# Hybrid decoder layer on eight cores: first tiles scaled and transposed by halves, later tiles requested behind the second weight group, 256-column products, the memory norm's weights loaded

## The edit

The memory norm's weights are no longer spread by four matmuls and four copies; they are loaded to all partitions (1 MB) ahead of the first `mem` tile. VectorE scales each tile in two halves, and a half can be transposed as soon as it is scaled. Tiles 4 to 7 are requested only after both halves of weight group 1 have landed, and weight groups 3 and on only after tile 7 has. The six 512-column products of groups 0, 1 and 2 on tiles 0 to 3 come first; those on tiles 4 to 7 are split in two of 256 columns (`qc` 3 and 4), so that each needs two tiles. ScalarE calls a Sqrt before the first tile arrives. The copies of tiles 0 to 3 are shared out between ScalarE and VectorE in another way.

```diff
-            grow = [at("grow_1", [128, D], F32, A_XP), at("mgrow_1", [128, D], F32, A_V + 8256)]
+            grow = at("grow_1", [128, D], F32, A_XP)
             def on_scalar(t, half):
-                return t % 2 == 0 or (t, half) == (3, 1)
+                return (t, half) in ((1, 1), (2, 0), (2, 1)) if t < 4 else t % 2 == 0
...
-            oslots += [("N", 0), ("N", 1), ("N", 2), ("N", 3), ("T", 0), ("T", 1), ("T", 2), ("T", 3), ("N", 4), ("N", 5)]
-            put("b", 0, 0, 0)
-            oslots += [("T", 4), ("N", 6)]
-            put("b", 0, 1, 0)
-            oslots += [("T", 5), ("N", 7)]
-            put("a", 1, 0, 0)
-            oslots += [("T", 6)]
-            put("a", 1, 1, 0)
-            oslots += [("T", 7), ("N", 8)]
-            put("b", 0, 0, 1)
...
+            def tboth(t):
+                return [("T", t, 0), ("T", t, 1)]
+
+            oslots += [("N", 0), ("T", 0, 0), ("N", 1), ("T", 0, 1), ("N", 2), ("T", 1, 0), ("N", 3), ("T", 1, 1), *tboth(2), *tboth(3)]
+            for t in range(2):
+                put("b", 0, t, 0)
+            oslots += [("N", 4), ("N", 5)]
+            for t in range(2):
+                put("a", 1, t, 0)
+            put("b", 2, 0, 0)
+            oslots += tboth(4)
+            oslots += [("N", 6)]
+            put("b", 2, 1, 0)
+            oslots += tboth(5)
+            oslots += [("N", 7)]
+            for wi, kind in ((0, "b"), (1, "a")):
+                put(kind, wi, 0, 3)
+                put(kind, wi, 1, 3)
+                if wi == 0:
+                    oslots += tboth(6)
+            put("b", 2, 0, 3)
+            oslots += tboth(7)
+            oslots += [("N", 8)]
+            put("b", 2, 1, 3)
+            put("b", 0, 0, 4)
+            put("b", 0, 1, 4)
+            oslots += [("N", 9)]
+            put("a", 1, 0, 4)
+            put("a", 1, 1, 4)
+            oslots += tboth(8)
+            put("b", 2, 0, 4)
+            oslots += tboth(9)
+            put("b", 2, 1, 4)
...
+            def span(qc):
+                return {0: (0, 512), 1: (512, 1024), 3: (512, 768), 4: (768, 1024)}[qc]
...
             def p2_sync(e):
                 for t in range(NTL):
                     if t >= 4:
-                        e.wait_ge(s_h, t - 3)
+                        e.wait_ge(s_h, 2 * (t - 3))
                     if t == 0:
-                        e.dma_start(out=grow[0][0:1, :], in_=g_rep_d[0:1, :]).then_inc(d_grep, 16)
-                        e.dma_start(out=grow[1][0:1, :], in_=mg_rep_d[0:1, :]).then_inc(d_mg, 16)
+                        e.dma_start(out=grow[0:1, :], in_=g_rep_d[0:1, :]).then_inc(d_grep, 16)
+                    if t == 4:
+                        e.wait_ge(d_wb[1][0], 16)
+                        e.wait_ge(d_wb[1][1], 16)
+                    if t == 10:
+                        e.dma_start(out=mg_rep[:], in_=mg_rep_d).then_inc(d_mg, 16)
...
             def p2_gpsimd(e):
-                for wi in range(1, 5):
-                    load(wi)
-                e.wait_ge(s_h, 10)
-                for wi in range(5, 20):
+                load(1)
+                load(2)
+                e.wait_ge(d_xb[3], 32)
+                for wi in range(3, 20):
+                    if wi == 5:
+                        e.wait_ge(s_h, 20)
                     load(wi)
...
             def p2_tensor(e):
-                for b in range(2):
-                    e.wait_ge((d_grep, d_mg)[b], 16)
-                    for n in range(4):
-                        if b == 1:
-                            e.wait_ge(s_gbe, n + 1)
-                        e.matmul(out=pmo[n][:], lhsT=ones_f[0:1, :], rhs=grow[b][0:1, n * 512:(n + 1) * 512], start=True, stop=True).then_inc(s_gbm, 1)
+                e.wait_ge(d_grep, 16)
+                for n in range(4):
+                    e.matmul(out=pmo[n][:], lhsT=ones_f[0:1, :], rhs=grow[0:1, n * 512:(n + 1) * 512], start=True, stop=True).then_inc(s_gbm, 1)
...
-                        if kind == "b" and qc < 2:
-                            e.wait_ge(*tr_evac(4 * qc + 2, 1))
-                            e.wait_ge(*tr_evac(4 * qc + 3, 0))
+                        if kind == "b" and qc == 0:
+                            e.wait_ge(*tr_evac(2, 0))
+                            e.wait_ge(*tr_evac(3, 0))
+                        if kind == "b" and qc in (3, 4):
+                            e.wait_ge(*tr_evac(2 * qc - 2, 1))
+                            e.wait_ge(*tr_evac(2 * qc - 1, 1))
...
             def p2_scalar(e):
                 e.wait_ge(s_cst, 3)
+                e.activation(out=cst[:, 3:4], in_=cst[:, 1:2], func=AF.Sqrt, bias=cst[:, 0:1], scale=1.0)
...
             def p2_vector(e):
-                        e.scalar_tensor_tensor(out=h_[:], in0=x_[:], scalar=s_[:, 2:3], in1=(g_rep if t < 10 else mg_rep)[:],
-                                               op0=ALU.mult, op1=ALU.mult).then_inc(s_h, 1)
-                        if t < 2:
-                            spread(1, 2 * t)
-                            spread(1, 2 * t + 1)
+                        if t >= 10:
+                            e.wait_ge(d_mg, 16)
+                        for half in range(2):
+                            sl = slice(half * 1024, (half + 1) * 1024)
+                            e.scalar_tensor_tensor(out=h_[:, sl], in0=x_[:, sl], scalar=s_[:, 2:3], in1=(g_rep if t < 10 else mg_rep)[:, sl],
+                                                   op0=ALU.mult, op1=ALU.mult).then_inc(s_h, 1)
```

More of the change, by code:

```diff
@@ L395, in put_group @@
                             put(kind, wi, ct, qc)
-            oslots += [("N", 0), ("N", 1), ("N", 2), ("N", 3), ("T", 0), ("T", 1), ("T", 2), ("T", 3), ("N", 4), ("N", 5)]
-            put("b", 0, 0, 0)
-            oslots += [("T", 4), ("N", 6)]
-            put("b", 0, 1, 0)
-            oslots += [("T", 5), ("N", 7)]
-            put("a", 1, 0, 0)
-            oslots += [("T", 6)]
-            put("a", 1, 1, 0)
-            oslots += [("T", 7), ("N", 8)]
-            put("b", 0, 0, 1)
-            oslots += [("N", 9)]
[L411 to L417, removed]
+            def tboth(t):
[23 more added lines that the diff above has]
+            put("b", 0, 1, 4)
+            oslots += [("N", 9)]
+            put("a", 1, 0, 4)
[4 more added lines that the diff above has]
+            put("b", 2, 1, 4)
             for t in range(2):
@@ L421, in build_nc @@
                 put("a", 1, t, 2)
-            put("b", 2, 1, 0)
             oslots += [("CV", 0, 6)]
-            put("b", 2, 1, 1)
-            put("b", 2, 0, 2)
-            put("b", 2, 1, 2)
+            for t in range(2):
+                put("b", 2, t, 2)
             fv, fs = 0, 0
@@ L435, in build_nc @@
                         fv += 1
-            oslots += [("T", 10), ("T", 11), ("CV", 16, 110)]
+            oslots += [*tboth(10), *tboth(11), ("CV", 16, 110)]
             for wi in range(4, 16):
@@ L514, in nev, with sigmoids_of @@
                 return ev_of[nacc(kind) - 1]
+            def span(qc):
+                return {0: (0, 512), 1: (512, 1024), 3: (512, 768), 4: (768, 1024)}[qc]
             def udst(ct, qc):
-                return uext[:, ct, 4 * qc:4 * qc + 4, 32:160] if qc < 2 else uext[:, ct, :, 0:32]
+                if qc == 2:
+                    return uext[:, ct, :, 0:32]
+                lo, hi = span(qc)
+                return uext[:, ct, lo // 128:hi // 128, 32:160]
             def usrc(pm_, qc):
-                return pm_[:, 0:512].rearrange("p (j t) -> p j t", t=128) if qc < 2 else pm_[:, 0:256].rearrange("p (j t) -> p j t", t=32)
+                if qc == 2:
+                    return pm_[:, 0:256].rearrange("p (j t) -> p j t", t=32)
+                lo, hi = span(qc)
+                return pm_[:, 0:hi - lo].rearrange("p (j t) -> p j t", t=128)
+            def sigmoids_of(gi, t, qc):
+                return max(m for m, a in enumerate(accs) if a[0] == "b" and a[2:4] == (gi, t) and (a[4] == qc or qc == 1 and a[4] in (3, 4)))
             KROW = [0, 1, 2, 3, 4, 5, 6, 7, 8, 9, 14, 15, 10, 11, 12, 13]
@@ L606, in p2_tensor @@
                 e.wait_ge(s_cst, 1)
-                for b in range(2):
-                    e.wait_ge((d_grep, d_mg)[b], 16)
-                    for n in range(4):
-                        if b == 1:
-                            e.wait_ge(s_gbe, n + 1)
-                        e.matmul(out=pmo[n][:], lhsT=ones_f[0:1, :], rhs=grow[b][0:1, n * 512:(n + 1) * 512], start=True, stop=True).then_inc(s_gbm, 1)
+                e.wait_ge(d_grep, 16)
+                for n in range(4):
+                    e.matmul(out=pmo[n][:], lhsT=ones_f[0:1, :], rhs=grow[0:1, n * 512:(n + 1) * 512], start=True, stop=True).then_inc(s_gbm, 1)
                 for slot in oslots:
                     if slot[0] == "T":
-                        t = slot[1]
-                        if t == 0:
+                        _, t, half = slot
+                        if (t, half) == (0, 0):
                             e.wait_ge(d_ident, 16)
```

(56 more changed lines are left out.)

## What the kernel has to compute

```python
h = rmsnorm(x, norm_g)                       # x (8192, 2048) f32
cv_a, cv_b, cv_gate, fq, fk, fv, f_logit, fox_gate, mq, mem_gate = split(h @ w_in)
u = causal_depthwise_conv(cv_a * sigmoid(cv_b), conv_w, conv_b)        # 512 channels, k = 31
y_conv = (silu(layernorm(u)) @ w_conv_pw) * silu(cv_gate)
y_fox = fox_attention(fq, fk, fv, log_sigmoid(f_logit + b_f)) * silu(fox_gate)   # 8 heads, causal
mk, mv = split(rmsnorm(mem, mem_norm_g) @ w_mem_kv)                     # mem (256, 2048)
y_mem = memory_attention(mq, mk, mv) * silu(mem_gate)                   # 4 heads
return rmsnorm(x + concat(y_conv, y_fox, y_mem) @ w_out, final_g)
```

## Where the time went without the edit

| | us |
|---|---|
| median of 3 runs | 1633.56 |
| lowest, highest | 1632.27, 1665.12 |
| slowest core of the profiled execution (its own time, the span) | 1631.7 |
| fastest core of that execution | 1621.4 |
| TensorE matmul busy | 1601.3 (98%) |
| VectorE busy | 760.2 (47%) |
| ScalarE busy | 935.4 (57%) |

### Profiler output for the unedited kernel

The page is one execution under the profiler, slowest core; times in us unless marked ns, Lnnn a source line. Parts: engine busy times, 40 slices in busy tenths (PEclk is TensorE's granted clock), DMA queues, the critical chain, the costliest instruction groups (busy, mean ns, idle before and its releaser), DMA issues.

```text
span 1631.7 us, 33033 instructions; the slowest of 8 cores (1621.4 to 1631.7 us)
## 1 busy us (share of the span) xinstructions
PE 1601.3 (98%) x10984; PEld 968.8 (59%) x10984; DVE 760.2 (47%) x1825; ACT 935.4 (57%) x1862; POOL 65.1 (4%) x101
## 2 busy tenths in 40 slices
PE   7999999999999999999999999999999999999997
PEld 4565884455656565656565656656565665665443
DVE  5399997522434343334333434343343343343444
ACT  6543343624868686868686867666464654622432
POOL 1001100120000000000000000000000000001000
PEclk9999999999999999999999999999999999999999
DMA  9999965685605060606061524425062351739442
GB/s 244 224 180 210 200 158 91 146 204 138 141 10 134 14 149 14 143 14 149 21 150 22 142 43 114 68 95 130 27 162 47 109 129 44 143 55 210 172 150 83
DMA packets 51572, 190.89 MB, mean 117 GB/s; under 512 B 8018, under 2 KB 12754, under 8 KB 44114
## 3 DMA queue, kind: packets, MB, share of 16 engines
q0 software_dynamic: 13792, 65.54, 25.4%
q1 hardware_dynamic: 33028, 118.51, 23.4%
q10 hardware_dynamic: 4592, 4.72, 0.9%
HBM read 241.70 MB, written 12.58 MB: 156 GB/s over the span
## 4 chain that ended last, share of the span: by engine, by line
PE 86%; DMA 9%; ACT 2%; issue 2%; DVE 1%; POOL 0%; SPq 0%; ACTq 0%; DVEq 0%; POOLq 0%
PE pm L1110 25%; PE pm L1096 23%; PE pmm L712 8%; PE pO L1144 8%; PE pS L1131 7%; PE pm L1162 6%; PE pmm L706 5%; DMA xp<-x_all 4%; DMA wv<-w_out 2%; DMA wb<-w_pack 2%; DMA xp<-w_in 1%; PE pmm L715 1%; DMA xb<-x_own 1%; ACT P L1228 1%; ACT xp L266 1%
## 5 line engine op out<-in xcount | busy, mean ns | idle before, releaser
L1096 PE MATMUL pm<-wv,xT 128*128 128x384 bf16 (+1 forms) x3072 | 515.5, 309 | 0.0
L1110 PE MATMUL pm<-xT,wk 128*128 128x512 bf16 x2048 | 505.8, 379 | 0.0
L1225 ACT ACTIVATE P<-pS,bdg,rstd 128x128 bf16<-128x128 f32 x512 | 233.3, 456 | 279.3 <-PE pS L1131 194.8
L1096 PEld LDWEIGHTS pm<-wv,xT 128*128 128x128 bf16 x3072 | 285.6, 98 | 116.9
L1110 PEld LDWEIGHTS pm<-xT,wk 128*128 128x128 bf16 x2048 | 184.6, 98 | 148.4
L1228 ACT ACTIVATE P<-pS,bnd,rstd 128x384 bf16<-128x384 f32 (+2 forms) x448 | 264.6, 591 | 0.0
L1144 PEld LDWEIGHTS pO<-V,P 128*128 128x128 bf16 x2304 | 189.2, 98 | 121.6 <-issue 7.4
L1144 PE MATMUL pO<-V,P 128*128 128x129 bf16 x2304 | 256.7, 221 | 1.0 <-DVE P L1323 0.7
L1131 PE MATMUL pS<-qT,KT 128*128 128x384 bf16 (+3 forms) x768 | 250.2, 326 | 4.7 <-ACT P L1228 3.9
L1231 ACT ACTIVATE P<-pS,bnd,rstd 128x384 bf16<-128x384 f32 (+2 forms) x256 | 170.0, 672 | 90.4 <-PE pS L1131 78.6
L1262 DVE CAST KT<-pm 128x512 bf16<-128x512 f32 x128 | 88.5, 691 | 234.8 <-PE pm L1110 234.7
(11 more groups left out here) (151 smaller groups left out, 890.0 us busy)
## 6 DMA issues: line engine op xcount, KB each, us to landing
xp<-x_all SPq DMA_DIRECT2D x128, 512.0 KB, 4.9
xT<-x_t POOLq DMA_DIRECT2D x32, 1024.0 KB, 11.7
wb<-w_pack POOLq DMA_DIRECT2D x44, 512.0 KB, 16.1
xp<-w_in SPq DMA_DIRECT2D x32, 512.0 KB, 8.2
xb<-x_own SPq DMA_DIRECT2D x8, 1024.0 KB, 12.7
xo<-x_own SPq DMA_DIRECT2D x8, 1024.0 KB, 6.4
out<-obuf SPq DMA_DIRECT2D x15, 512.0 KB, 2.7
wv<-w_out POOLq DMA_DIRECT2D x8, 512.0 KB, 20.7
```

The source lines that it names most:

```text
L1096: inst = e.matmul(out=pm[gi % 2][:, 0:w], lhsT=x_[:, k, i * 128:(i + 1) * 128], rhs=wv[:, k, c0:c0 + w], start=(k == 0), stop=(k == 15))
L1110: inst = e.matmul(out=pm[gi % 2][:], lhsT=wk[:, k, h * 128:(h + 1) * 128], rhs=x_[:, k, :], start=(k == 0), stop=(k == 15))
L1225: inst = e.activation(out=P[t % NPB][:, 0:128], in_=pS[t % 2][:, 0:128], func=AF.Exp, bias=bdg[c % 2][:, kt, h:h + 1], scale=r_)
```

## Timing with the edit

The kernel now needs 0.9% more time.

The changed kernel took 1647.12 us (median of 4 runs, 1645.71 to 1649.58), beside 1632.91 us for the kernel before on the same chip: a ratio of 1.009, 95% interval 1.0077 to 1.0103. The forecast was 1630.5 us. So counted, the kernel before takes 1632.27 us here, and the loss is 14.9 us.

What follows compares the result with a forecast made beforehand. TensorE's early start and later waits were taken as the bound: 5.6 us ahead if kept, 0.6 us if transfers bind the later stage; half way, 3 us off 1633.56, gave 1630.5 us, range 1624 to 1637.

Steps and rivals of the forecast that it cites:

- The end is set by how early TensorE's own work gets going.: Whole kernel: TensorE hardly idle behind the first 60 us, so its early start and later waits set the end.
- Weights in by 33.5 us, tile 4 near 40, tile 5 near 47.: Early loads: four weight halves alone at 3.4 us each, in by about 33.5 us; tiles 4 and 5 follow.
- About 5 us of squares, scaling and transposes, so the first 256-column product near 52.6 us, 5.6 us ahead of the kernel before.: Behind tile 5: first 256-column product near 52.6 us, six products done by then; 7.0 - 2.1 + 0.7 = 5.6 us ahead.
- the 7.03 us of broadcasting the memory norm's weights: Kernel start: the products start at 28.64 us behind this broadcast, which the change removes with its four copies.
- The added megabyte, 3.4 us.: Memory norm's weights loaded to all partitions: 3.4 us more DMA; a transfer-bound stage at 149 to 165 us gains only 0.6 us.
- the slow way: Tiles held back, weights alone not filling the DMA engines: tile 5 5 us later, later stage 4 us later, 1638 us.

## Looking back

### Why the prediction was wrong

**The main cause.** The changed kernel is 14.9 us slower because of its order of work. The new order runs twelve 512-column products' worth ahead of the halo tiles' products, where the old one ran ten, and ScalarE and VectorE reach the halo tiles behind them. The convolution, a chain on VectorE with hardly a pause, can start only behind the halo products: at 96.1 us for 83.3 (medians of the cores), and the second stage starts 12.8 us later too. On the profiled cores two parts make this up: 7.0 us of products moved ahead of the halo products, which TensorE gives back as 6.7 us of waits for VectorE at 108 to 125 us, and 5.8 us by which TensorE's own work is late when it reaches them.

The same two products' worth alone, moved ahead in the kernel before, made it 8.1 us slower (1640.00 for 1631.90 us, ratio 1.0049). The changed kernel with the old order of work put back, and the tile requests with it, took the time of the kernel before (1635.31 for 1635.56 us on another chip, ratio 1.000, 0.9987 to 1.0013), which takes in both parts. The requests alone, put back in the new order, gained nothing (1646.69 and 1647.28 us for 1647.12), so it is the order. Parts of it don't add up singly: with the four products of group 2 put back behind the halo products the waits for VectorE went, but the convolution started only 1 us earlier, as the products had filled TensorE's waits for tiles (one run of 1642.92 us).

**The end is set by how early TensorE's own work gets going.** This is the step that failed, by leaving VectorE out. TensorE was 98% busy and never waited for VectorE at 60 to 140 us, so its start looked like all that counted. But VectorE was as full there: busy 19.02 and 18.54 of 20 us in the stretches from 100 to 140 us, numbers in the same rows from which the prediction took the DMA share. That TensorE didn't wait came from 10.5 us of its work that lay behind the halo products while VectorE did twelve steps; the change left 3.5 us there. In every kernel run, the second stage began 255 to 262 us after the convolution's start, whatever TensorE had done by then. The sum had no term for this chain; it cost 6.7 us.

**Weights in by 33.5 us, tile 4 near 40, tile 5 near 47.** This was near. The chain of the changed kernel, in order of time:

```profile
20.52 13.82 DMA wb<-w_pack
34.41 9.62 DMA xb<-x_own
```

The weights came at 34.3 us, 0.8 us behind the forecast. Tile 4 came at 44 us, 4 us later; tile 5 was there by 47.74 us, when its squares started without a wait.

**About 5 us of squares, scaling and transposes, so the first 256-column product near 52.6 us, 5.6 us ahead of the kernel before.** This term was the one of the wrong size, and of the wrong sign. The product started at 61.67 us. ScalarE has one order for all its jobs (changed kernel, core 0):

```profile
44.17 1.91 ACT L758 ACTIVATE hb<-xb 128x2048 bf16<-128x2048 f32 x1 [9.00 <-DMA xb<-x_own]
...
46.25 1.28 ACT L760 ACT_TABLE_LOAD   x1
...
50.13 1.28 ACT L823 ACT_TABLE_LOAD   x1
...
51.92 1.92 ACT L765 COPY hTo<-pT 128x1024 bf16<-128x1024 bf16 x2
53.72 1.93 ACT L758 ACTIVATE hb<-xb 128x2048 bf16<-128x2048 f32 x1
```

The squares and roots of tiles 4 to 6, a Sigmoid between them, and a table load of 1.28 us at each turn from root to Sigmoid and back: eleven loads between 28 and 90 us on core 0, seven before. VectorE waits for tile 6's root (57.5 us) ahead of tile 5's copies, and TensorE behind them. With those copies put first the wait fell from 3.79 to 1.09 us. The 5.6 us ahead became about 3 us behind at this point, and at the halo products 5.8 us behind, the 7.0 us of moved products not counted. The start gave little: the 7.03 us of broadcasting the memory norm's weights went, but the first product came only 2.4 us earlier (26.24 for 28.64 us).

The Trainium skill, "ScalarE: Activation LUTs", section "What ACT_TABLE_LOAD costs", puts a load at about 1283 ns and a drain of 1380 ns beside it. The trace agrees on the load (1283 ns in the mean of 12); the drain is not seen here: the load that starts at 46.25 us ends where the root starts (47.54 us).

**The clock was no term of the sum.** It is part of those 5.8 us. Stretches of 20 us on core 0, first of the changed kernel and then of the kernel before (busy time of TensorE, its weight loads, VectorE, ScalarE, GpSimd; then the granted clock, the DMA share and GB/s):

```profile
40.00:60.00 20.00, 13.19 (x71) 6.54 (x69) 8.72 (x11) 15.40 (x18) 2.12 (x4) 0.83 0.91 290
60.00:80.00 20.00, 18.33 (x169) 16.01 (x170) 8.87 (x13) 13.31 (x19) 0.00 (x0) 0.91 1.03 233
```

```profile
40.00:60.00 20.00, 16.13 (x96) 7.97 (x97) 11.05 (x12) 14.83 (x18) 0.00 (x0) 1.00 1.02 252
60.00:80.00 20.00, 20.00 (x138) 11.91 (x136) 5.00 (x6) 8.03 (x12) 1.16 (x3) 1.00 1.04 200
```

Around each of TensorE's two waits of 4.98 and 3.32 us the granted clock is at 1.2 GHz for a while: it stands at 0.50 of full speed from 49.8 to 54 us and from 63 to 65 us (means of 0.83 and 0.91 in the two stretches). The product behind the first takes 5.63 us for 3.6, the two behind the second 5.32 for 3.6: 3.7 us more. By the Trainium skill, "TensorE: Matmul & The Clock Gate", section "What's actually happening", idleness is what lowers this clock; the trace agrees: the clock fell during the wait of 4.98 us and just behind that of 3.32 us.

**The added megabyte, 3.4 us.** It doesn't explain the loss. With the old order and the megabyte both in, the kernel took the time of before to within 0.13% (2 us). There ScalarE did wait longer for pieces of `w_in` (31.5 us for 23.3 at 100 to 172 us, core 1), and the second stage started 3.2 us later in the median of the cores, but the time didn't show it; this kernel ran on a chip on which the kernel before took 1635.56 us, not 1632.27, so a part of the 3.2 us can be the chip's. No run loads less of it alone, so its own price, and whether a gain elsewhere in the change makes up for it, stays open.

**The range and the slow way.** 1624 to 1637 us came from the same sum, with transfers as the only thing that could take the gain back. The slow way named, weights that alone don't fill the DMA engines while the tiles are held back, did not happen: the engines' share was 1.02 from 20 to 40 us. No rival asked what another engine's chain would do.

### What to carry to other kernels

A full engine that never waits can be held by another that is as full; before moving work on it, read the busy time of every engine in the stretch and ask how much work lies behind the one product that starts the other engine's chain. Where that chain has no pause, moving independent products ahead of that product can cost their whole time, though TensorE's own sum of work is unchanged: here 8.1 us for 7.0 us of products. Where several engines walk one common list, a tile that has landed is still not handled until all that stands ahead of it in each engine's order is done: here an earlier request gained nothing.

### What was not expected of the hardware

The eight transposes of tile 0's first half took 1.01 us at 12.46 us of the changed kernel, and eight took 0.61 us at 85.27 us; sixteen took 1.89 us at 16.82 us of the kernel before, and 1.06 us at 63.70 us. So the first ones ran at little over half the rate, though the granted clock stands at 1.00 in that stretch (0 to 20 us). The first product of 16 matmuls took 5.35 us for 3.6 in the kernel before, with the same 1.00. So at the start of these kernels the granted clock of the profile is not to be relied on, and the length of like instructions is the better gauge.

The squares of a tile cost 1.9 us on ScalarE, and the root behind them 0.3 us, but with the table load 1.6 us, nearly as much again.
